# Expert weights in three 4 MB loads instead of six 2 MB loads, with interleaved lane halves

### Which function is being tuned?

```python
def expert_ffn(xb, w_gu, b_gu, w_d, b_d):
    gu = xb @ w_gu + b_gu                       # w_gu: 1024 x 2048 per expert (8 MB)
    gate = jnp.minimum(gu[..., :EXPERT_FF], SWIGLU_LIMIT)
    up = jnp.clip(gu[..., EXPERT_FF:], -SWIGLU_LIMIT, SWIGLU_LIMIT)
    glu = gate * jax.nn.sigmoid(SWIGLU_ALPHA * gate)
    return ((up + 1.0) * glu) @ w_d + b_d       # w_d: 1024 x 1024 per expert (4 MB)
```

### Which lines change?

An expert becomes three loads of 4 MB: two halves of gate/up and the whole of down, each with 32 KB in one run per partition. They go into six slots of 4 MB, the same space as before. The very first load of each slot is still made as two 2 MB halves, in the old order of the old slots. Model rows are grouped in fours instead of pairs, so the gather reads other columns of the tokens. Partition p of the down weights now holds hidden rows 8p to 8p+7, so the lane halves hold hidden columns 8q to 8q+3 and 8q+4 to 8q+7, and PE reads its gate/up weights in runs of four columns with gaps of four.

```diff
-PER_E = 6
+PER_E = 3
-AHEAD = RING + 4
+AHEAD = 6
-SLOT_AT = 2 * [3, 10, 4, 0, 11, 9, 1, 2, 5, 6, 7, 8]
+SLOT_AT = 2 * [5, 0, 1, 2, 3, 4]
+FIRST_AT = [3, 10, 4, 0, 11, 9, 1, 2, 5, 6, 7, 8]
...
     def expert_slot(p):
         s = SLOT_AT[p]
-        return ring[:, s, :] if s < RING else extra[s - RING]
+        if s < RING // 2:
+            return ring[:, 2 * s:2 * s + 2, :].rearrange("p a n -> p (a n)")
+        return arena[:, 2 * SLOT * (s - RING // 2):2 * SLOT * (s - RING // 2 + 1)]
...
-    w_gu_v = w_gu[0].rearrange("e (c p k) f -> p e c (k f)", p=P, k=2)
-    w_dn_v = w_down[0].rearrange("e (c p k) n -> p e c (k n)", p=P, k=4)
+    w_gu_v = w_gu[0].rearrange("e (c p k) f -> p e c (k f)", p=P, k=4)
+    w_dn_v = w_down[0].rearrange("e (p k) n -> p e (k n)", p=P)
...
+    def hidden(w, half):
+        return w.rearrange("p (q e) -> p q e", e=KT)[:, :, 4 * half:4 * half + 4]
...
-            load_expert(n)
+            n = SLOT_AT.index(s // 2)
+            part = slice(SLOT * (s % 2), SLOT * (s % 2 + 1))
+            sp.dma_start(expert_slot(n)[:, part], weights(n, n // PER_E)[:, part]).then_inc(wide_in[s // 2], 16)
...
-                    for ch in range(4):
+                    for ch in range(2):
                         if r == 0:
                             expert_chunk_here(pe, it, u * PER_E + ch)
-                        for k in range(2):
-                            f = 2 * ch + k
+                        for k in range(4):
+                            f = 4 * ch + k
                             for j, b in ((0, gate_bank), (1, up_bank)):
                                 for c, lanes in halves:
-                                    ins = mm(b[lanes, :], xg[:, f, own],
-                                             gate_up(u * PER_E + ch)[:, k, j * FF + c * 512:j * FF + c * 512 + 512],
+                                    ins = mm(b[lanes, :].rearrange("p (q e) -> p q e", e=4), xg[:, f, own],
+                                             hidden(gate_up(u * PER_E + ch)[:, k, j * FF:(j + 1) * FF], c),
                                              f == 0, f == KT - 1)
...
-                    for half in range(2):
-                        if r == 0:
-                            expert_chunk_here(pe, it, u * PER_E + 4 + half)
-                        for j in range(4):
-                            for c, lanes in halves:
-                                ins = mm(out_bank[lanes, :], av[:, 2 * j + half, :],
-                                         down_rows(u * PER_E + 4 + half)[:, j, c * 512:c * 512 + 512],
-                                         half == 0 and j == 0, half == 1 and j == 3)
-                        if last:
-                            ins.then_inc(chunk_done, 1)
+                    if r == 0:
+                        expert_chunk_here(pe, it, u * PER_E + 2)
+                    for j in range(KT):
+                        for c, lanes in halves:
+                            ins = mm(out_bank[lanes, :], av[:, 2 * (j % 4) + j // 4, :],
+                                     down_rows(u * PER_E + 2)[:, j, c * 512:c * 512 + 512], j == 0, j == KT - 1)
+                    ins.then_inc(chunk_done if last else y_part, 1)
```

More of the change, by code:

```diff
@@ L195, in build @@
     bg_raw = part(2048, [2 * FF])
-    extra = [arena[:, SLOT * i:SLOT * (i + 1)] for i in range(4)]
     raw = part(0, [2, 512], small)
@@ L247, in build @@
     consts = sem("consts")
-    slot_in = [sem(f"slot_in{s}") for s in range(AHEAD)]
+    slot_in = [sem(f"slot_in{s}") for s in range(PRE_RING)]
+    wide_in = [sem(f"wide_in{s}") for s in range(AHEAD)]
     written = [sem(f"bank_written{b}") for b in range(8)]
@@ L352, in expert_chunk_here @@
         s = SLOT_AT[p]
-        before = len([c for c in range(PRE) if c % PRE_RING == s]) + SLOT_AT[:p].count(s)
-        eng.wait_ge(slot_in[s], it * (16 * SLOT_AT.count(s)) + 16 * (before + 1))
+        eng.wait_ge(wide_in[s], it * (16 * SLOT_AT.count(s)) + 16 * (2 + SLOT_AT[:p].count(s)))
     def take_bank(eng, name):
@@ L384, in expert_slot, with in_fours @@
         s = SLOT_AT[p]
-        return ring[:, s, :] if s < RING else extra[s - RING]
+        if s < RING // 2:
+            return ring[:, 2 * s:2 * s + 2, :].rearrange("p a n -> p (a n)")
+        return arena[:, 2 * SLOT * (s - RING // 2):2 * SLOT * (s - RING // 2 + 1)]
     def gate_up(p):
-        return expert_slot(p).rearrange("p (k n) -> p k n", k=2)
+        return expert_slot(p).rearrange("p (k n) -> p k n", k=4)
     def down_rows(p):
-        return expert_slot(p).rearrange("p (k n) -> p k n", k=4)
+        return expert_slot(p).rearrange("p (k n) -> p k n", k=KT)
     w_in_v = w_in[0].rearrange("(k p) n -> p k n", p=P)
-    w_gu_v = w_gu[0].rearrange("e (c p k) f -> p e c (k f)", p=P, k=2)
-    w_dn_v = w_down[0].rearrange("e (c p k) n -> p e c (k n)", p=P, k=4)
-    def in_pairs(k):
-        return slice(2 * P * (k // 2) + k % 2, 2 * P * (k // 2 + 1), 2)
+    w_gu_v = w_gu[0].rearrange("e (c p k) f -> p e c (k f)", p=P, k=4)
+    w_dn_v = w_down[0].rearrange("e (p k) n -> p e (k n)", p=P)
+    def in_fours(k):
+        return slice(4 * P * (k // 4) + k % 4, 4 * P * (k // 4 + 1), 4)
+    def hidden(w, half):
+        return w.rearrange("p (q e) -> p q e", e=KT)[:, :, 4 * half:4 * half + 4]
     block = ctx.enter_context(nc.Block())
@@ L440, in _, with weights @@
                 sp.dma_start(wkvb, w_kv_b[0].rearrange("p (h n) -> p h n", h=HEADS)).then_inc(kv_here, 16)
+        def weights(n, ee):
+            k = n % PER_E
+            if k < 2:
+                return w_gu_v[:, bass.ds(ee, 1), k, :].rearrange("p a f -> p (a f)")
+            return w_dn_v[:, bass.ds(ee, 1), :].rearrange("p a f -> p (a f)")
         def load_expert(n, it=None):
-            e, k = n // PER_E, n % PER_E
             p = n % BODY
[L446 to L451, removed]
+            e = n // PER_E
+            sp.dma_start(expert_slot(p), weights(n, e if it is None else it * UNROLL + e))\
+              .then_inc(wide_in[SLOT_AT[p]], 16)
         def last_in_slot(n):
             return next(q for q in range(n - 1, -1, -1) if SLOT_AT[q % BODY] == SLOT_AT[n % BODY])
-        for n in range(AHEAD):
-            s = SLOT_AT[n]
+        for s in FIRST_AT:
             if s < PRE_RING:
@@ L479, in _ @@
             load_expert(n)
[L480 to L483, removed]
+        last_here = max(q for q in range(NE * PER_E) if SLOT_AT[q % BODY] == 0)
+        sp.wait_ge(chunk_done, last_here + 1)
+        sp.dma_start(gfin, g_final.rearrange("(a d) -> a d", a=1).to_broadcast([P, D])).then_inc(gfin_here, 16)
         out_v = out[0].rearrange("(t p) d -> p t d", p=P)
@@ L549, in _ @@
         bank_full(pool, f"pv{HEADS - 1}")
-        pool.dma_start(gain[:, :].rearrange("p (c k) -> p c k", k=2),
-                       g_ffn[0].rearrange("(c p k) -> p c k", p=P, k=2)).then_inc(late_here, 16)
+        pool.dma_start(gain[:, :].rearrange("p (c k) -> p c k", k=4),
+                       g_ffn[0].rearrange("(c p k) -> p c k", p=P, k=4)).then_inc(late_here, 16)
         pool.dma_start(brt[:, :], b_router[0:1, :].to_broadcast([P, NE])).then_inc(late_here, 16)
@@ L755, in experts @@
                     if r == rounds - 1:
-                        act.wait_ge(chunk_done, it * (UNROLL * PER_E) + (u * PER_E + 4))
+                        act.wait_ge(chunk_done, it * (UNROLL * PER_E) + (u * PER_E + 2))
                     else:
@@ L766, in experts @@
                     if r == rounds - 1:
-                        act.wait_ge(chunk_done, it * (UNROLL * PER_E) + (u * PER_E + 6))
+                        act.wait_ge(chunk_done, it * (UNROLL * PER_E) + (u * PER_E + 3))
                     else:
@@ L1489, in _ @@
         for j in range(2 * FF // P):
-            lo = FF * (j // KT) + 512 * (j % 2)
+            lo = FF * (j // KT) + 4 * (j % 2) + (j % KT) // 2
             ins = nc.tensor.transpose(bank[0][:, NE * j:NE * j + NE],
-                                      bg_raw[0:NE, lo + (j % KT) // 2:lo + 512:4], ident[0:NE, 0:NE])
+                                      bg_raw[0:NE, lo:FF * (j // KT + 1):KT], ident[0:NE, 0:NE])
         filled("bgT", ins)
@@ L1512, in gather @@
                 for t in range(TT):
-                    ins = mm(b[:, k * P:k * P + P], hn[:, t, in_pairs(4 * i + k)], su[:, t, :],
+                    ins = mm(b[:, k * P:k * P + P], hn[:, t, in_fours(4 * i + k)], su[:, t, :],
                              t == 0, t == TT - 1)
@@ L1558, in experts @@
                         pe.wait_ge(gate_read, n + 1)
-                    for ch in range(4):
+                    for ch in range(2):
                         if r == 0:
                             expert_chunk_here(pe, it, u * PER_E + ch)
-                        for k in range(2):
-                            f = 2 * ch + k
+                        for k in range(4):
+                            f = 4 * ch + k
                             for j, b in ((0, gate_bank), (1, up_bank)):
```

(26 more changed lines are left out.)

### What does the profiler show before the change?

The page is one execution under the profiler, slowest core; times in us unless marked ns, Lnnn a source line. Parts: engine busy times, 40 slices in busy tenths (PEclk is TensorE's granted clock), DMA queues, the critical chain, the costliest instruction groups (busy, mean ns, idle before and its releaser), DMA issues.

```text
span 1144.5 us, 13640 instructions
## 1 busy us (share of the span) xinstructions
PE 1048.0 (92%) x5357; PEld 510.3 (45%) x5357; DVE 284.1 (25%) x562; ACT 256.7 (22%) x482; POOL 27.5 (2%) x82
## 2 busy tenths in 40 slices
PE   5999999989999999999999999898989889898985
PEld 3967889834343434343434434342424333332332
DVE  4456778311111111111111211111111110111112
ACT  4543565411111111111211111111111110121103
POOL 3040000000000000000000000000000000000000
PEclk9999999899999999999999999999999999999998
DMA  9741338999999999999999999999999999999992
GB/s 332 254 147 74 121 140 301 378 407 420 428 427 428 429 429 429 428 427 430 429 427 427 431 428 428 428 429 429 429 428 427 430 429 427 427 431 428 428 426 114
DMA packets 39971, 432.35 MB, mean 378 GB/s; under 512 B 3955, under 2 KB 5030, under 8 KB 15334
## 3 DMA queue, kind: packets, MB, share of 16 engines
q1 hardware_dynamic: 39216, 431.40, 90.2%
q0 software_dynamic: 224, 0.55, 0.2%
q10 hardware_dynamic: 502, 0.02, 0.0%
HBM read 430.91 MB, written 1.05 MB: 377 GB/s over the span
## 4 chain that ended last, share of the span: by engine, by line
PE 68%; DMA 17%; DVE 6%; SPq 4%; issue 2%; ACT 2%; POOL 1%; another core or an unknown queue 0%; DVEq 0%; ACTq 0%; POOLq 0%
PE psum L1239 64%; DMA ring<-in_w_gu 17%; SPq L451 4%; PE psum L1589 2%; DVE small L1187 1%; DVE small L1177 1%; DVE small L1188 1%; DVE small L1182 1%; ACT small L760 1%; DVE w_lo L838 1%; DVE small L1184 0%; PE psum L1579 0%; PE psum L1388 0%; PE psum L1262 0%
## 5 line engine op out<-in xcount | busy, mean ns | idle before, releaser
L1239 PE MATMUL psum<-ring,x 128*64 128x512 f32 x1792 | 401.2, 595 | 27.3 <-DMA ring<-in_w_gu 24.7
L1239 PEld LDWEIGHTS psum<-ring,x 128*64 128x64 f32 x1792 | 124.8, 137 | 284.8 <-issue 235.3
L1239 PE MATMUL psum<-arena,small 128*64 128x512 f32 x768 | 171.0, 594 | 27.6 <-DVE small L1188 27.6
L1177 DVE TENSOR_TENSOR small<-psum,small 128x512 f32<-128x512 f32 x32 | 22.1, 692 | 562.7 <-PE psum L1589 562.7
L760 ACT ACTIVATE small<-psum 128x512 f32<-128x512 f32 x64 | 34.7, 594 | 386.9 <-PE psum L1239 386.9
L1239 PEld LDWEIGHTS psum<-arena,small 128*64 128x64 f32 x768 | 53.7, 137 | 141.3 <-issue 100.5
L771 ACT ACTIVATE x<-psum 64x512 f32<-64x512 f32 x64 | 37.9, 593 | 270.3 <-PE psum L1239 269.5
L1239 PE MATMUL psum<-small,hn 128*128 128x128 f32 x544 | 68.4, 285 | 0.9 <-DVE small L1114 0.9
L1239 PEld LDWEIGHTS psum<-small,hn 128*128 128x128 f32 x544 | 67.0, 200 | 1.0 <-issue 1.0
L1239 PE MATMUL psum<-x,small 128*128 128x512 f32 x136 | 65.6, 606 | 1.3 <-ACT x L771 1.3
L1239 PE MATMUL psum<-ring,small 128*64 128x512 f32 x256 | 58.5, 598 | 0.0
(11 more groups left out here) (235 smaller groups left out, 822.2 us busy)
## 6 DMA issues: line engine op xcount, KB each, us to landing
ring<-in_w_gu SPq DMA_DIRECT2D x112, 2048.0 KB, 43.5
arena<-in_w_down SPq DMA_DIRECT2D x48, 2048.0 KB, 40.0
arena<-in_w_gu SPq DMA_DIRECT2D x16, 2048.0 KB, 41.9
ring<-in_w_down SPq DMA_DIRECT2D x16, 2048.0 KB, 37.5
ring<-in_w_in SPq DMA_DIRECT2D x7, 2048.0 KB, 13.8
ring<-in_w_o SPq DMA_DIRECT2D x2, 2048.0 KB, 7.9
ring<-in_w_fox_out SPq DMA_DIRECT2D x1, 2048.0 KB, 8.0
ring<-in_w_mla_out SPq DMA_DIRECT2D x1, 2048.0 KB, 7.9
```

The source lines that it names most:

```text
L1177: nc.vector.tensor_tensor(gt, turned_view[0], bias(0), ALU.add).then_inc(gate_read, 1)
L1239: return nc.tensor.matmul(o, lhsT, rhs, start=start, stop=stop, skip_group_check=True)
```

### How long did it take before?

| what | value |
|---|---|
| time, median of 3 | 1146.87 us (1145.6 to 1147.47) |
| profiled execution, its own time | 1146.18 us |
| profiled execution, span | 1144.5 us |
| granted TensorE clock, mean | 0.993 |
| PE busy | 1048.0 us (92%) |
| VectorE / ScalarE busy | 284.1 / 256.7 us |
| DMA, mean over the span | 378 GB/s |
| chain that ended last | PE 68%, DMA 17%, VectorE 6%, SyncE's queue 4% |

### What happened to the run time?

The edit cost 2.7% of the run time.

The changed kernel takes 1177.23 us (median of 4 runs, 1176.4 to 1178.21) beside 1146.46 us for the kernel before in the same comparison: a ratio of 1.0268, 95% interval 1.0251 to 1.0286. It is 30.8 us slower. The profiled execution has a span of 1176.1 us instead of 1144.5 us.

What follows compares the result with a forecast made beforehand. The prediction took the DMA rate, plus PE's work after the last loads, to bound the kernel. Rate -8 us and tail +3.7 us, with nothing for start or strided reads, gave about -4.5 us: 1142.4 us, range 1132 to 1152.

Steps and rivals of the forecast that it cites:

- the strided reads as free: PE's matmul reads: no time added, since the 595 ns of a 128x512 matmul looks paced by arithmetic, not reading.
- the DMA rate, with the work left after the last loads, sets the end: Expert part: the end hangs on 428.5 GB/s loads, costing 940 us, and what PE still does after the last ones.
- The DMA rate, 8 us expected: Expert weight loads: runs doubled from 16 to 32 KB raise the rate; 8 us less counted.
- the line through the packet times: Weight loads: 612 ns and about 90 ns packets leave 16 ns fixed per packet, giving 434 GB/s, 12 us less.
- The later tail, 3.7 us expected: After the last gate/up load: half of gate/up is left for PE instead of a 3.68 us quarter, 3.7 us more.
- Nothing added at the start: First loads keep their times and halves; the first expert's two halves are among the first five, so nothing added.
- The forecast gain of 4.5 us: Whole kernel: -8 us for rate plus 3.7 us for tail, about -4.5 us.
- The rival that was named for a slower kernel: Expert loads: 32 KB runs keep 428.5 GB/s, only the later tail remains, 1150.6 us; chance of slower 0.25.
- off the path: PE in the expert part: off the path at first, but its stock of landed weights used up by the late stage.

### Why was the prediction wrong?

**Main cause.** The 30.8 us come from the weight loads of the gather, the small matmuls that pick an expert's tokens. The change groups the model rows in fours, so the gather takes every fourth column of the tokens as weights instead of every second. A load of 128 columns went from 200 to 329 ns, and a gather of 32 matmul records from 3.93 to 7.62 us. With this one slice put into the kernel before, the time was 1178.12 us, against 1177.23 us for the whole change; with the whole change but the tokens stored so that the gather reads neighbouring columns, it was 1146.39 us, level with the kernel before. This last one is called the mended kernel below.

**The step that failed** is the one that took the strided reads as free and gave them no term in the sum, because the 595 ns of a 128x512 matmul look paced by arithmetic. That held for the operand it looked at, the gate/up columns that stream through PE in runs of four (593 ns after). It was carried over to every strided read of the change, and the gather, whose columns the diff also changes, was not priced. There single columns, every fourth, are read, and the strided operand is the weight load, and the loads set the pace: in the changed kernel they are busy for 128.2 of the gather's 129.6 us. Whether single columns at that distance would also slow the operand that streams, no run here shows. A hint stood in the trace before. Among its weight loads by line, the transposes that take every fourth column of `raw` (L1589) took 208 ns, those of neighbouring columns of `sw` (L1579) 140 ns:

```profile
L1589 PEld LDWEIGHTS psum<-ident,small 128*128 128x128 f32 x256 | 34.6, 208 | 32.8 <-ACT small L760 29.1 <-issue 3.7
...
L1579 PEld LDWEIGHTS psum<-ident,small 128*128 128x128 f32 x32 | 3.2, 140 | 13.0 <-issue 13.0
```

It was no more than a hint: the kernel's first transposes, of neighbouring columns of `hn`, also took 226 ns a load, at 10 to 13 us.

**That the DMA rate, with the work left after the last loads, sets the end.** True of the kernel before, and not of the kernel after, since PE was close behind. Before, PE needed 54.06 us for two experts wherever it did not wait. From 231.8 us, sixteen pairs at that pace end at 1096.7 us, and the 2.7 us that the changed kernel's last pair ran over its pace make it 1099.4; PE in fact ended at 1128.7. So PE had, by this estimate, about 29 us to give before it would show. The gather took 61 us more, and 61.2 - 29.3 = 31.9 us is what PE's end moved (1128.7 to 1160.6).

**The DMA rate, 8 us expected from runs of 32 instead of 16 KB.** The rate rose as forecast. Between 400 and 1000 us the loads moved 431 to 433 GB/s instead of 428 to 429, in the changed and in the mended kernel. For 402.7 MB that is 932 instead of 940 us, 7.6 us less. That 8 was met so closely is partly luck: the line through the packet times gave 434 GB/s and 12 us, and was cut to 8 by judgement. The forecast also took the old rate as steady from 232 us on; the kernel before moved 416 GB/s between 231 and 300 us and 428 only after that, so 7.6 us is rather too much.

**The later tail, 3.7 us expected.** The forecast let half of gate/up instead of a quarter be left for PE after the last gate/up load. The size came out, but not by that way, so this was luck. By the DMA share of its last stretches, the mended kernel's loads end near 1115.6 us and PE at 1126.9, 11.3 us later; before, near 1120.8 and at 1128.7, 7.9 us later. That is 3.4 us more. But before, PE still waited for the last quarter of the last expert:

```profile
1112.29 3.65 PE L1239 MATMUL psum<-ring,x 128*64 128x512 f32 x16 [1.25 <-DMA ring<-in_w_gu]
```

In the mended kernel its last wait for weights was for the second half of the last expert but one:

```profile
1077.86 8.78 PE L1250 MATMUL psum<-ring,x 128*64 128x512 f32 x32 [2.33 <-DMA ring<-in_w_gu]
```

The last expert's weights were there when PE came to them, and from 1077.86 us on it ran for 49.0 us without waiting for a load. After that wait of 2.33 us the granted clock was 0.65 from 1078 to 1080 us and 0.50 (the 1.2 GHz level) to 1082, and the half took 8.78 us where most earlier ones took 7.09. So 1.7 of the 3.4 us go with the clock.

**Nothing added at the start.** This missed by some 3 us. In the mended kernel, 241 GB/s were moved between 230 and 240 us, instead of 382 before. At 432 GB/s that gap is 3.3 us. The first slot is now given back after a half of gate/up instead of a quarter: the first load into a freed slot is issued 7.3 us after PE's first gate/up matmul (230.22 and 237.52 us) and not 3.9 us (231.77 and 235.64). That this is the reason was argued and not isolated; the kernel before with only the gather's columns changed had the old quarters and still moved just 223 GB/s there, with PE later at its first matmul (233.11 us).

**The sum without the gather.** 7.6 us gained, less 3.4 at the tail and 3.3 at the start, leaves about 1 us, and the mended kernel came out even with the kernel before (0.9995, 0.9983 to 1.0007). Each term is read from one execution, and the first gathers of the two already start 1.5 us apart (223.78 and 222.31 us). The forecast gain of 4.5 us lies outside that interval, so it would not have come even without the loss. **The rival that was named for a slower kernel** (the old rate and a later tail, 1150.6 us) did not occur: the rate rose, and the loss came from the gather.

### What carries over to other kernels?

When a weight layout changes, follow the new order through every operand that has to match it, and price each one by where it is used: here runs of four columns cost nothing in the operand that streams, while every fourth column took 64% more time in a weight load than every second. Before calling an engine off the path, work out how far off: here an estimated 29 us over 900, which one small group ate up when its busy time nearly doubled. If an order has to be changed, do it where an operand is written once (storing the tokens in the gather's order removed the whole loss) and not where it is loaded seventeen times.

### What was not expected of the hardware?

The weight loads of every fourth column hardly follow TensorE's clock. In the changed kernel the granted clock fell between 220 and 222 us, after PE had been busy without a break from 216 to 220. The first gather starts at 223.8 us: the clock is 0.50 (the 1.2 GHz level) until 226, 0.64 on average in the next 2 us, and 1.00 after that. The gather's instructions alone, by stretch, in the changed kernel:

```profile
222.00:232.00 10.00, 7.71 (x32) 7.54 (x32) 0.00 (x0) 0.00 (x0) 0.00 (x0) 0.73 1.00 398
276.00:288.00 12.00, 7.62 (x32) 7.54 (x32) 0.00 (x0) 0.00 (x0) 0.00 (x0) 1.00 0.99 427
```

It takes 7.71 us there and 7.62 us later at a granted clock of 1.00 (2.4 GHz). With every second column, in the kernel before, the same two gathers take 5.47 and 3.93 us:

```profile
223.78 5.47 PE L1239 MATMUL psum<-small,hn 128*128 128x128 f32 x32 [0.87 <-DVE small L1114]
...
275.19 3.93 PE L1239 MATMUL psum<-small,hn 128*128 128x128 f32 x32
```

So the gather of every second column took 1.54 us more where the granted clock was lower, and that of every fourth column 0.09 us more. That the reading of the columns sets the pace of the second is an inference.
